# RWKV scan in two directions: PSUM banks of outputs and inverse levels, order of the outputs, queues of the inverse's loads

## Chip, cores and metric

The kernel runs on one core of one Trainium2 chip. The metric is the device time of one execution in microseconds (us), the median of three runs.

## The reference

The whole kernel computes two blocks of a network over 1024 tokens of width 1024 in float32. The part at issue is the RWKV mixer of the first block: a recurrence over the tokens for 8 heads of 64 channels, run once forwards and once backwards, the two results added.

```python
def rwkv7_scan(r, decay, k, v, kk, b, reverse):
    ...
    def step(S, inp):
        r_t, w_t, k_t, v_t, kk_t, b_t = inp
        sa = jnp.einsum('bhij,bhj->bhi', S, -kk_t)
        S = (S * w_t[:, :, None, :] + sa[..., None] * b_t[:, :, None, :]
             + v_t[..., None] * k_t[:, :, None, :])
        return S, jnp.einsum('bhij,bhj->bhi', S, r_t)
    ...
    _, y = lax.scan(step, S0, xs, reverse=reverse)
    return jnp.moveaxis(y, 0, 1)

def rwkv7_mixer(...):
    ...
    y = (rwkv7_scan(r_h, heads(decay[:, :, 0]), k_h, v_h, kk, b_h, False)
         + rwkv7_scan(r_h, heads(decay[:, :, 1]), k_h, v_h, kk, b_h, True))
    ...
```

## The kernel before

The scan takes the 1024 tokens in 16 chunks of 64, both directions at once (d = 0 from the first chunk on, d = 1 from the last), so that 8 lanes (4 pairs of heads in each direction) go through one step of the loop over `u`. Inside a chunk the recurrence becomes matrix products: gram matrices NM and MM, the inverse of a unit triangular 64x64 matrix (XT), the chunk's U, the new state S, and the outputs ("yy"). Three chunks are in flight: step u takes chunk u through state and outputs, brings the inverse of chunk m = u+1 from 16x16 blocks to 64x64 in two levels ("p4", "l4", then "p5", "l5"), and makes gram matrices, transposes and the 16x16 inverses of chunk n = u+2. The 16x16 inverses are a forward substitution on VectorE, of 30 dependent operations at the end of each step; their input N16 and their result go through DRAM, on SyncE's queue: store of NM, sixteen loads of N16, store of Z16, eight loads into ZZ. Every second step also makes the cumulative sums of the decay ("cum") on TensorE and their exponentials on ScalarE. Each direction has four of the eight PSUM banks (numbers 4d to 4d+3), and the order of the waits on these banks, on VectorE's results and on the loads sets the order of the work; `self.fb` and `self.hb` read a bank or half of one.

Of the kernel before, what the change touches and what calls it, by code (L numbers as in the profile page):

```python
# [10 lines left out]
ALU = mybir.AluOpType  # L11
# [200 lines left out]
class Kernel:  # L212
    def __init__(self, nc, ins, out):
        self.nc, self.i, self.out = nc, ins, out
        self.counters = []
        self.pe = self.engine("pe", nc.tensor)
        self.act = self.engine("act", nc.scalar)
        self.dve = self.engine("dve", nc.vector)
        self.pool = self.engine("pool", nc.gpsimd)
        self.sp = self.engine("sp", nc.sync)  # L220
        self.engines = (self.pe, self.act, self.dve, self.pool, self.sp)
        self.t_misc, self.t_h, self.t_st, self.t_in = (self.transfer(n) for n in ("t_misc", "t_h", "t_st", "t_in"))
        self.t_n, self.t_z, self.t_keep = (self.transfer(n) for n in ("t_n", "t_z", "t_keep"))
        self.t_k, self.t_r = ([self.transfer(f"{n}{k}") for k in range(8)] for n in ("t_k", "t_r"))
        self.t_b = [self.transfer(f"t_b{k}") for k in range(4)]
        self.t_lat = [self.transfer(f"t_lat{k}") for k in range(2)]
        self.t_x = [self.transfer(f"t_x{k}") for k in range(3)]
        self.t_a = [self.transfer(f"t_a{k}") for k in range(4)]
        self.t_w = [self.transfer(f"t_w{n}") for n in range(2)]
        self.t_d = [self.transfer(f"t_d{n}") for n in range(2)]  # L230
        self.t_out = [self.transfer(f"t_out{n}") for n in range(2)]
        self.ps = nc.alloc_psum_tensor("ps", [PART, 8, HALF], F32)
        self.room, self.made, self.also = 0, 0, {}
        self.dram = {}
        for n, shape in (("h", (NBLK, PART, D)), ("rows", (4, D)), ("la", (NBLK, PART, 512)), ("sg", (2, NBLK + 1, PART, RW)), ("lo", (3, PART, TOK)),
                         ("nd", (2, LANES, PART, CH)), ("zd", (2, 8, 4, 2, 2, 16, 16)), ("v", (PART, 4, TOK)), ("y_gla", (PART, 4, TOK)),
                         ("rpb", (HEADS, RPB_R, GRID, PART))):
            self.dram[n] = nc.dram_tensor(f"{n}_dram", shape, F32, kind="Internal").ap()
# [1078 lines left out]
    def rwkv_scan_sp(self):  # L1317
# [8 lines left out]
        for n in range(NSUB):  # L1326
# [14 lines left out]
            sp.wait_ge(self.t_z["out", n])  # L1341
            if n >= 2:
                sp.wait_ge(pe["l4", n - 2, 1], dve["zz", n - 2, 1])
            for k in range(8):
                sp.e.dma_start(self.ZZ[n % 2][16 * k:16 * k + 16, :, :, :, 16 * (k % 4):16 * (k % 4) + 16].rearrange("i x d w c -> i (x d w) c"),
                               zd[n % 2, k].rearrange("x d w i c -> i (x d w) c")).then_inc(*self.t_z.one("in", n))
        self.meet(sp, "rwkv_scan")

    def hb(self, d, b, at=0):
# [25 lines left out]
    def rwkv_scan_pe(self):  # L1375
# [10 lines left out]
        for u in range(-2, NSUB):  # L1386
            n, m = u + 2, u + 1
            if u >= 0:
                tok = [w[0] // CH for w in self.gla_where(u // 2, u % 2)]
                S, XT, AR, BKT, MM, NM = self.S[u % 2], self.XT[u % 2], self.AR[u % 3], self.BKT[u % 3], self.MM[u % 3], self.NM[u % 3]  # L1390
                v = lambda l, H: self.VT[H, tok[l // 4], l % 4, :]
                for d in range(2):
                    pe.wait_ge(dve["scaled", u, d])
                    if u % 2 and (u + 3) // 2 < NBLK:
                        pe.wait_ge(act["Ei", (u + 3) // 2, d])
                    elif u:
                        pe.wait_ge(act["U", u - 1, d])
                    self.heads_pe(d, 2, CH, 0, ((lambda l, H: MM[H, l, 0, :], v), (lambda l, H: AR[H, l, 0, :], lambda l, H: S[H, l, :])), "rh", u, d)
            if n < NSUB:
                AR_n = self.AR[n % 3]  # L1400
# [12 lines left out]
            if u >= 0:  # L1413
                for d in range(2):
                    pe.wait_ge(act["U", u, d])
                    if u:
                        pe.wait_ge(dve["y", u - 1, d])
                    self.heads_pe(d, 3, CH, 0, ((lambda l, H: BKT[H, l, 1, :], v), (lambda l, H: BKT[H, l, 0, :], lambda l, H: self.U[H, l, :])), "ss", u, d)
            if u >= 0:
                for d in range(2):  # L1420
                    pe.wait_ge(dve["S", u, d])
                    self.heads_pe(d, 3, CH, 0, ((lambda l, H: S[H, l, :], lambda l, H: AR[H, l, 1, :]), (v, lambda l, H: MM[H, l, 1, :]),
                                                (lambda l, H: self.U[H, l, :], lambda l, H: NM[H, l, 1, :])), "yy", u, d)
            if n < NSUB:
                for d in range(2):
                    pe.wait_ge(dve["nm", n, d])
# [5 lines left out]
                    tr.then_inc(*pe.one("tr", n, d))  # L1432
            if 0 <= m < NSUB:
                NM_m, ZZ, ZZ2 = self.NM[m % 3], self.ZZ[m % 2], self.ZZ2
                pe.wait_ge(self.t_z["in", m])
                for d in range(2):
                    if n < NSUB:
                        pe.wait_ge(act["BKT", n, d])
                    else:
                        pe.wait_ge(dve["xt", u, d])  # L1440
                    self.heads_pe(d, 0, CH, 0, ((lambda l, H: NM_m[H, l, 0, :], lambda l, H: ZZ[H, l % 4, l // 4, 0, :]),), "p4", m, d)
            if 0 <= m < NSUB:
                for d in range(2):
                    pe.wait_ge(dve["t4", m, d])
                    if n < NSUB:
                        pe.wait_ge(dve["mm", n, d])
                    for x in range(4):
                        for H in H01:
                            pe.e.matmul(ps[H, 4 * d + 1, x * PART:x * PART + CH], ZZ[H, x, d, 1, :], self.T[H, 4 * d + x, :], start=True, stop=True)
                            mm = pe.e.matmul(ps[H, 4 * d + 1, x * PART + CH:(x + 1) * PART], self.T[H, 4 * d + x, :], ZZ[H, x, d, 1, :],  # L1450
                                             start=True, stop=True)
                    mm.then_inc(*pe.one("l4", m, d))
            if u % 2 == 0 and (u + 4) // 2 < NBLK:
# [5 lines left out]
            if 0 <= m < NSUB:  # L1459
                for d in range(2):  # L1460
                    pe.wait_ge(dve["zz", m, d])
                    self.heads_pe(d, 0, CH, 0, ((lambda l, H: NM_m[H, l, 0, :], lambda l, H: ZZ2[H, l, 0, :]),), "p5", m, d)
                for d in range(2):
                    pe.wait_ge(dve["t5", m, d])
                    self.heads_pe(d, 1, CH, 0, ((lambda l, H: self.T[H, l, :], lambda l, H: ZZ2[H, l, 1, :]),), "l5", m, d)
        self.meet(pe, "rwkv_scan")

    def rwkv_scan_act(self):
        pe, act, dve, ps = self.pe, self.act, self.dve, self.ps
# [17 lines left out]
        for u in range(-2, NSUB):  # L1487
            if u >= 0:
# [3 lines left out]
                for d in range(2):  # L1492
                    act.wait_ge(pe["uu", u, d])
                    act.e.activation(self.U[:, L[d]], self.hb(d, 2, 256), ACTF.Copy).then_inc(*act.one("U", u, d))
            if u + 2 < NSUB:
                for d in range(2):
                    act.wait_ge(pe["tr", u + 2, d])
# [36 lines left out]
    def rwkv_scan_dve(self):  # L1534
# [28 lines left out]
        for u in range(-2, NSUB):  # L1563
# [6 lines left out]
            if n < NSUB:  # L1570
                for w, to, name in ((0, self.NM[n % 3], "nm"), (1, self.MM[n % 3], "mm")):
                    for d in range(2):
                        dve.wait_ge(pe[("gb", "gk")[w], n, d])
                        dve.e.tensor_tensor(to[:, L[d]].rearrange("p l a b -> p l (a b)"), self.fb(d, w),
                                            rep(self.gram_mask[:, d].rearrange("p a b -> p (a b)"), 4), ALU.mult).then_inc(*dve.one(name, n, d))
            if u >= 0:
                for d in range(2):
                    tok = self.gla_where(u // 2, u % 2)[d][0]
                    yv = self.B[:, 0:4, tok:tok + CH]
                    dve.wait_ge(pe["yy", u, d])  # L1580
                    dve.e.tensor_tensor(yv, yv, self.hb(d, 3), ALU.add).then_inc(*dve.one("y", u, d))
            if u + 3 < NSUB:
                products(u + 3)
            if u >= 0 and m < NSUB:
                for d in range(2):
                    dve.e.tensor_tensor(Sn[:, L[d]], Sn[:, L[d]], rep_last(self.F[m % 3][:, L[d]], CH), ALU.mult).then_inc(*dve.one("scaled", m, d))
            if 0 <= m < NSUB:
                for d in range(2):
                    dve.wait_ge(pe["p4", m, d])
                    dve.e.tensor_tensor(self.T[:, L[d]], self.hb(d, 0), rep(self.lev_mask[:, 0, d], 4), ALU.mult).then_inc(*dve.one("t4", m, d))  # L1590
            if 0 <= m < NSUB:
                for d in range(2):
                    dve.wait_ge(pe["l4", m, d])
                    dve.e.tensor_tensor(self.ZZ2[:, L[d]], self.ZZ[m % 2][:, :, d],
                                        self.fb(d, 1).rearrange("p l (w c) -> p l w c", w=2), ALU.subtract).then_inc(*dve.one("zz", m, d))
                for d in range(2):
                    dve.wait_ge(pe["p5", m, d])
                    dve.e.tensor_tensor(self.T[:, L[d]], self.hb(d, 0), rep(self.lev_mask[:, 1, d], 4), ALU.mult).then_inc(*dve.one("t5", m, d))
                for d in range(2):
                    dve.wait_ge(pe["l5", m, d])  # L1600
                    dve.e.tensor_tensor(self.XT[m % 2][:, L[d]], self.ZZ2[:, L[d], 1], self.hb(d, 1), ALU.subtract).then_inc(*dve.one("xt", m, d))
            if n < NSUB:
                self.substitute_dve(n)
        self.meet(dve, "rwkv_scan")
# [1406 lines left out]
```

## Time and profile before

| | before |
|---|---|
| median of three runs, us | 3775.36 (3765.24 to 3780.02) |
| the profiled execution's own time, us | 3766.57 |
| its span in the profile, us | 3765.3 |
| PE busy, us (share of the span) | 3310.5 (88%) |
| DVE busy | 2288.5 (61%) |
| ACT busy | 988.5 (26%) |
| the scan, from 757 to 1235 us: length | 478.00 |
| PE, DVE, ACT busy in the scan, us | 373.25, 317.46, 74.14 |
| granted TensorE clock in the scan, share of full | 0.91 |

PE is TensorE's matmuls, DVE VectorE, ACT ScalarE, SP SyncE; "SPq" is SyncE issuing DMA transfers. In a row of the timeline the first number is the start in us from the span's start, the second the length; what stands in brackets is the idle time of the engine just before, and the instruction that ended it. L1362 is the line of `heads_pe`, through which most of the scan's matmuls go.

### The profile page before, as it was taken

To read this page: it belongs to the slowest core of one execution; us is meant where nothing else is said; L and a number is where in the kernel's file an instruction comes from. 1 tells how busy PE (TensorE), PEld (TensorE's weight loads), DVE (VectorE), ACT (ScalarE), POOL (GpSimd) and SP (SyncE) were. 2 spreads that over 40 slices of the span, in tenths; PEclk is the share of its full clock that TensorE was granted. 3 is DMA by queue.
4 is the path that set the end of the run, shared out by engine and by line. 5 is a ranking of instruction groups with operands and counts; after the bars stand their busy time and mean duration, and the time that the engine had idled before them with its cause. 6 is when DMAs were issued, how large, how long until landed. Compare 5 with 4: busy or idle time off the path is not lost.

```text
span 3765.3 us, 56674 instructions
## 1 busy us (share of the span) xinstructions
PE 3310.5 (88%) x24667; PEld 2740.1 (73%) x24667; DVE 2288.5 (61%) x3161; ACT 988.5 (26%) x1464; POOL 367.6 (10%) x202
## 2 busy tenths in 40 slices
PE   7988798568787699999999987998888989999997
PEld 5777686367777477888888766885776768888885
DVE  5758565447776444444444466897555566666666
ACT  4543142121110222111111244112455221211212
POOL 2510043000000300000000021000001011111110
PEclk9988698589998799999999999998999989999999
DMA  4410154111211212111111202113001011111111
GB/s 136 131 31 11 43 171 125 50 41 29 37 33 24 99 56 62 51 51 43 42 51 51 95 29 68 51 44 93 1 1 53 23 43 45 56 45 45 56 45 62
DMA packets 261824, 209.29 MB, mean 56 GB/s; under 512 B 87000, under 2 KB 223975, under 8 KB 260935
## 3 DMA queue, kind: packets, MB, share of 16 engines
q1 hardware_dynamic: 247751, 180.50, 16.3%
q10 hardware_dynamic: 13824, 25.17, 2.2%
q8 instruction: 193, 3.16, 0.4%
q14 instruction: 56, 0.46, 0.0%
HBM read 172.84 MB, written 30.95 MB: 54 GB/s over the span
## 4 chain that ended last, share of the span: by engine, by line
PE 70%; DVE 17%; ACT 5%; DMA 2%; SPq 2%; issue 2%; POOL 2%; DVEq 0%; ACTq 0%; POOLq 0%
PE ps L1925 22%; PE ps L1940 15%; PE ps L1788 5%; PE ps L617 4%; PE ps L619 4%; PE ps L618 4%; PE ps L1362 2%; PE ps L2673 2%; DVE Yc L2550 2%; DVE s_Z L1531 2%; DVE s_tmp L1530 2%; PE ps L2649 2%; SPq L1336 1%; PE ps L672 1%; PE ps L2659 1%
## 5 line engine op out<-in xcount | busy, mean ns | idle before, releaser
L2967 DVE TENSOR_TENSOR H<-H,ps 128x1024 f32<-128x1024 f32 x256 | 312.7, 1221 | 181.4 <-PE ps L1940 174.6
L2090 DVE TENSOR_TENSOR fsum<-fsum,ps 128x1024 f32<-128x1024 f32 x168 | 205.2, 1221 | 312.5 <-PE ps L1940 310.4
L1940 PE MATMUL ps<-dh,hh 128*128 128x512 f32 x864 | 340.7, 394 | 20.3 <-DVE hl L1905 14.3
L1940 PE MATMUL ps<-dl,hh 128*128 128x512 f32 x864 | 339.1, 392 | 0.0
L1940 PE MATMUL ps<-dh,hl 128*128 128x512 f32 x864 | 338.9, 392 | 0.0
L1925 PE MATMUL ps<-hn_h,uh 128*128 128x512 f32 x704 | 276.4, 393 | 7.0 <-DVE ul L1629 4.6
L1925 PE MATMUL ps<-hn_h,ul 128*128 128x512 f32 x704 | 276.0, 392 | 0.0
L1925 PE MATMUL ps<-hn_l,uh 128*128 128x512 f32 x704 | 276.0, 392 | 0.0
L1925 PE MATMUL ps<-hx_h,uh 128*128 128x512 f32 x512 | 201.6, 394 | 7.8 <-DVE hx_l L1905 5.3
L1940 PEld LDWEIGHTS ps<-dh,hh 128*128 128x128 f32 x864 | 163.8, 190 | 58.1 <-DVE hl L1905 15.9
L1925 PE MATMUL ps<-hx_l,uh 128*128 128x512 f32 x512 | 201.3, 393 | 0.0
L1925 PE MATMUL ps<-hx_h,ul 128*128 128x512 f32 x512 | 201.1, 393 | 0.0
L1940 PEld LDWEIGHTS ps<-dh,hl 128*128 128x128 f32 x864 | 163.7, 189 | 34.4
L1940 PEld LDWEIGHTS ps<-dl,hh 128*128 128x128 f32 x864 | 164.0, 190 | 33.6
L1925 PEld LDWEIGHTS ps<-hn_h,uh 128*128 128x128 f32 x704 | 133.4, 189 | 35.3 <-DVE ul L1629 5.0
L2550 DVE SCALAR_TENSOR_TENSOR Yc<-cp,cols,Yc 128x1024 f32<-128x1024 f32 x120 | 154.2, 1285 | 4.3
L2300 POOL TENSOR_TENSOR a_x<-a_x,a_t 128x512 f32<-128x512 f32 x84 | 127.1, 1513 | 283.7 <-ACT a_t L2289 281.2
L1925 PEld LDWEIGHTS ps<-hn_l,uh 128*128 128x128 f32 x704 | 133.4, 189 | 27.7
L1925 PEld LDWEIGHTS ps<-hn_h,ul 128*128 128x128 f32 x704 | 133.3, 189 | 27.7
L2937 POOL TENSOR_TENSOR dw<-dw,g_row 128x1024 f32<-128x1024 f32 x32 | 78.7, 2461 | 708.7 <-DMA dw<-in_w_mlp_dram 708.7
L617 PE MATMUL ps<-hx_h,cw 128*128 128x512 f32 x320 | 129.9, 406 | 18.1 <-DVE cw L597 8.4
L2946 ACT ACTIVATE relu<-ps 128x1024 f32<-128x1024 f32 x32 | 32.9, 1029 | 403.9 <-PE ps L1925 403.9
(474 smaller groups left out, 7670.0 us busy)
## 6 DMA issues: line engine op xcount, KB each, us to landing
aw<-in_w_ada_dram ACTq DMA_DIRECT2D x96, 256.0 KB, 2.9
uw<-in_w_mlp_dram SPq DMA_DIRECT2D x32, 512.0 KB, 4.3
dw<-in_w_mlp_dram SPq DMA_DIRECT2D x32, 512.0 KB, 5.2
uw<-in_ffn_gate_dram SPq DMA_DIRECT2D x22, 512.0 KB, 4.0
uw<-in_ffn_up_dram SPq DMA_DIRECT2D x22, 512.0 KB, 5.4
dw<-in_ffn_down_dram SPq DMA_DIRECT2D x22, 512.0 KB, 6.0
cw<-in_w_in_dram SPq DMA_DIRECT2D x20, 512.0 KB, 3.9
o_w<-in_w_out_dram SPq DMA_DIRECT2D x16, 512.0 KB, 13.2
```

The source lines that it names most:

```text
L617: pe.e.matmul(ps[0:m, 2 * (j % 2) + h, :], wh[:, k, :], xh, start=(k == 0), stop=False)
L618: pe.e.matmul(ps[0:m, 2 * (j % 2) + h, :], wh[:, k, :], xl, start=False, stop=False)
L619: mm = pe.e.matmul(ps[0:m, 2 * (j % 2) + h, :], wl[:, k, :], xh, start=False, stop=(k == kc - 1))
L1362: mm = pe.e.matmul(self.ps[H, 4 * d + b, at_x:at_x + r.shape[-1]], lhsT(4 * d + x, H), r, start=(n == 0), stop=(n == len(terms) - 1))
L1788: mm = pe.e.matmul(self.ps[:, 2 * (t % 2) + hf, :], x[a](k), w[b](k)[:, half(hf)], start=(n == 0 and m == 0), stop=(n == len(order) - 1 an ...
L1925: mm = pe.e.matmul(ps[:, 2 * pair + h, :], w[:, col], x[h][v][:, k, :], start=(k == 0 and m == 0), stop=(k == DC - 1 and m == 2))
L1940: mm = pe.e.matmul(ps[:, 2 * pair + hf, :], v[s][:, blk(t)], w[:, half(hf)], start=(m == 0), stop=(m == 2))
L2090: return dve.c.tensor_tensor(f, f, new, ALU.add) if g else dve.c.tensor_copy(f, new)
L2300: pool.c.tensor_tensor(acc[:], acc[:], self.a_t[who][:], ALU.add).then_inc(*pool.one("ada", q, who))
L2550: dve.c.scalar_tensor_tensor(out=o, in0=x[:, w:w + TOK], scalar=self.col("dw", n + 4 * w), in1=o, op0=ALU.mult, op1=ALU.add) \
L2937: pool.e.tensor_tensor(w, w, self.g2_row[:], ALU.mult).then_inc(*pool.one("m", "dw", g))
L2967: return dve.c.tensor_tensor(h, h, self.ps[:, 4 + 2 * (t % 2):6 + 2 * (t % 2), :], ALU.add)
```

## The change

The outputs "yy" go to bank 2 instead of bank 3, which the state's product "ss" uses; they no longer wait for VectorE's state update. Those of the first direction follow "ss", those of the second direction come after level four's first product "p4" of the next chunk, and VectorE adds them after it has masked that product. "p4" and "p5" go to bank 1 instead of 0, "l4" to bank 0 instead of 1, "l5" to the second half of bank 1; the waits follow the banks. Of the eight loads of ZZ in each step, the odd ones are issued by ScalarE, after its copies of U, and have a counter of their own; the even ones stay with SyncE.

```diff
--- before.py
+++ after.py
@@ -224,6 +224,7 @@
         self.t_k, self.t_r = ([self.transfer(f"{n}{k}") for k in range(8)] for n in ("t_k", "t_r"))
         self.t_b = [self.transfer(f"t_b{k}") for k in range(4)]
         self.t_lat = [self.transfer(f"t_lat{k}") for k in range(2)]
+        self.t_zb = self.transfer("t_zb")
         self.t_x = [self.transfer(f"t_x{k}") for k in range(3)]
         self.t_a = [self.transfer(f"t_a{k}") for k in range(4)]
         self.t_w = [self.transfer(f"t_w{n}") for n in range(2)]
@@ -1341,9 +1342,7 @@
             sp.wait_ge(self.t_z["out", n])
             if n >= 2:
                 sp.wait_ge(pe["l4", n - 2, 1], dve["zz", n - 2, 1])
-            for k in range(8):
-                sp.e.dma_start(self.ZZ[n % 2][16 * k:16 * k + 16, :, :, :, 16 * (k % 4):16 * (k % 4) + 16].rearrange("i x d w c -> i (x d w) c"),
-                               zd[n % 2, k].rearrange("x d w i c -> i (x d w) c")).then_inc(*self.t_z.one("in", n))
+            self.inverse_back(sp, self.t_z, n, range(0, 8, 2))
         self.meet(sp, "rwkv_scan")
 
     def hb(self, d, b, at=0):
@@ -1393,8 +1392,8 @@
                     pe.wait_ge(dve["scaled", u, d])
                     if u % 2 and (u + 3) // 2 < NBLK:
                         pe.wait_ge(act["Ei", (u + 3) // 2, d])
-                    elif u:
-                        pe.wait_ge(act["U", u - 1, d])
+                    if u:
+                        pe.wait_ge(act["U", u - 1, d], dve["y", u - 1, d])
                     self.heads_pe(d, 2, CH, 0, ((lambda l, H: MM[H, l, 0, :], v), (lambda l, H: AR[H, l, 0, :], lambda l, H: S[H, l, :])), "rh", u, d)
             if n < NSUB:
                 AR_n = self.AR[n % 3]
@@ -1416,11 +1415,12 @@
                     if u:
                         pe.wait_ge(dve["y", u - 1, d])
                     self.heads_pe(d, 3, CH, 0, ((lambda l, H: BKT[H, l, 1, :], v), (lambda l, H: BKT[H, l, 0, :], lambda l, H: self.U[H, l, :])), "ss", u, d)
+            def outputs(d):
+                self.heads_pe(d, 2, CH, 0, ((lambda l, H: S[H, l, :], lambda l, H: AR[H, l, 1, :]), (v, lambda l, H: MM[H, l, 1, :]),
+                                            (lambda l, H: self.U[H, l, :], lambda l, H: NM[H, l, 1, :])), "yy", u, d)
+
             if u >= 0:
-                for d in range(2):
-                    pe.wait_ge(dve["S", u, d])
-                    self.heads_pe(d, 3, CH, 0, ((lambda l, H: S[H, l, :], lambda l, H: AR[H, l, 1, :]), (v, lambda l, H: MM[H, l, 1, :]),
-                                                (lambda l, H: self.U[H, l, :], lambda l, H: NM[H, l, 1, :])), "yy", u, d)
+                outputs(0)
             if n < NSUB:
                 for d in range(2):
                     pe.wait_ge(dve["nm", n, d])
@@ -1432,22 +1432,24 @@
                     tr.then_inc(*pe.one("tr", n, d))
             if 0 <= m < NSUB:
                 NM_m, ZZ, ZZ2 = self.NM[m % 3], self.ZZ[m % 2], self.ZZ2
-                pe.wait_ge(self.t_z["in", m])
+                pe.wait_ge(self.t_z["in", m], self.t_zb["in", m])
                 for d in range(2):
                     if n < NSUB:
-                        pe.wait_ge(act["BKT", n, d])
+                        pe.wait_ge(dve["mm", n, d])
                     else:
                         pe.wait_ge(dve["xt", u, d])
-                    self.heads_pe(d, 0, CH, 0, ((lambda l, H: NM_m[H, l, 0, :], lambda l, H: ZZ[H, l % 4, l // 4, 0, :]),), "p4", m, d)
+                    self.heads_pe(d, 1, CH, 0, ((lambda l, H: NM_m[H, l, 0, :], lambda l, H: ZZ[H, l % 4, l // 4, 0, :]),), "p4", m, d)
+            if u >= 0:
+                outputs(1)
             if 0 <= m < NSUB:
                 for d in range(2):
                     pe.wait_ge(dve["t4", m, d])
                     if n < NSUB:
-                        pe.wait_ge(dve["mm", n, d])
+                        pe.wait_ge(act["BKT", n, d])
                     for x in range(4):
                         for H in H01:
-                            pe.e.matmul(ps[H, 4 * d + 1, x * PART:x * PART + CH], ZZ[H, x, d, 1, :], self.T[H, 4 * d + x, :], start=True, stop=True)
-                            mm = pe.e.matmul(ps[H, 4 * d + 1, x * PART + CH:(x + 1) * PART], self.T[H, 4 * d + x, :], ZZ[H, x, d, 1, :],
+                            pe.e.matmul(ps[H, 4 * d, x * PART:x * PART + CH], ZZ[H, x, d, 1, :], self.T[H, 4 * d + x, :], start=True, stop=True)
+                            mm = pe.e.matmul(ps[H, 4 * d, x * PART + CH:(x + 1) * PART], self.T[H, 4 * d + x, :], ZZ[H, x, d, 1, :],
                                              start=True, stop=True)
                     mm.then_inc(*pe.one("l4", m, d))
             if u % 2 == 0 and (u + 4) // 2 < NBLK:
@@ -1459,11 +1461,18 @@
             if 0 <= m < NSUB:
                 for d in range(2):
                     pe.wait_ge(dve["zz", m, d])
-                    self.heads_pe(d, 0, CH, 0, ((lambda l, H: NM_m[H, l, 0, :], lambda l, H: ZZ2[H, l, 0, :]),), "p5", m, d)
+                    self.heads_pe(d, 1, CH, 0, ((lambda l, H: NM_m[H, l, 0, :], lambda l, H: ZZ2[H, l, 0, :]),), "p5", m, d)
                 for d in range(2):
                     pe.wait_ge(dve["t5", m, d])
-                    self.heads_pe(d, 1, CH, 0, ((lambda l, H: self.T[H, l, :], lambda l, H: ZZ2[H, l, 1, :]),), "l5", m, d)
+                    self.heads_pe(d, 1, CH, 256, ((lambda l, H: self.T[H, l, :], lambda l, H: ZZ2[H, l, 1, :]),), "l5", m, d)
         self.meet(pe, "rwkv_scan")
+
+    def inverse_back(self, eng, counter, n, ks):
+
+        zd = self.dram["zd"]
+        for k in ks:
+            eng.e.dma_start(self.ZZ[n % 2][16 * k:16 * k + 16, :, :, :, 16 * (k % 4):16 * (k % 4) + 16].rearrange("i x d w c -> i (x d w) c"),
+                            zd[n % 2, k].rearrange("x d w i c -> i (x d w) c")).then_inc(*counter.one("in", n))
 
     def rwkv_scan_act(self):
         pe, act, dve, ps = self.pe, self.act, self.dve, self.ps
@@ -1492,6 +1501,11 @@
                 for d in range(2):
                     act.wait_ge(pe["uu", u, d])
                     act.e.activation(self.U[:, L[d]], self.hb(d, 2, 256), ACTF.Copy).then_inc(*act.one("U", u, d))
+            if 0 <= u + 1 < NSUB:
+                act.wait_ge(self.t_z["out", u + 1])
+                if u >= 1:
+                    act.wait_ge(pe["l4", u - 1, 1], dve["zz", u - 1, 1])
+                self.inverse_back(act, self.t_zb, u + 1, range(1, 8, 2))
             if u + 2 < NSUB:
                 for d in range(2):
                     act.wait_ge(pe["tr", u + 2, d])
@@ -1573,32 +1587,37 @@
                         dve.wait_ge(pe[("gb", "gk")[w], n, d])
                         dve.e.tensor_tensor(to[:, L[d]].rearrange("p l a b -> p l (a b)"), self.fb(d, w),
                                             rep(self.gram_mask[:, d].rearrange("p a b -> p (a b)"), 4), ALU.mult).then_inc(*dve.one(name, n, d))
+            def outputs(d):
+                tok = self.gla_where(u // 2, u % 2)[d][0]
+                yv = self.B[:, 0:4, tok:tok + CH]
+                dve.wait_ge(pe["yy", u, d])
+                dve.e.tensor_tensor(yv, yv, self.hb(d, 2), ALU.add).then_inc(*dve.one("y", u, d))
+
             if u >= 0:
-                for d in range(2):
-                    tok = self.gla_where(u // 2, u % 2)[d][0]
-                    yv = self.B[:, 0:4, tok:tok + CH]
-                    dve.wait_ge(pe["yy", u, d])
-                    dve.e.tensor_tensor(yv, yv, self.hb(d, 3), ALU.add).then_inc(*dve.one("y", u, d))
+                outputs(0)
             if u + 3 < NSUB:
                 products(u + 3)
             if u >= 0 and m < NSUB:
+                dve.wait_ge(dve["S", u, 1])
                 for d in range(2):
                     dve.e.tensor_tensor(Sn[:, L[d]], Sn[:, L[d]], rep_last(self.F[m % 3][:, L[d]], CH), ALU.mult).then_inc(*dve.one("scaled", m, d))
             if 0 <= m < NSUB:
                 for d in range(2):
                     dve.wait_ge(pe["p4", m, d])
-                    dve.e.tensor_tensor(self.T[:, L[d]], self.hb(d, 0), rep(self.lev_mask[:, 0, d], 4), ALU.mult).then_inc(*dve.one("t4", m, d))
+                    dve.e.tensor_tensor(self.T[:, L[d]], self.hb(d, 1), rep(self.lev_mask[:, 0, d], 4), ALU.mult).then_inc(*dve.one("t4", m, d))
+            if u >= 0:
+                outputs(1)
             if 0 <= m < NSUB:
                 for d in range(2):
                     dve.wait_ge(pe["l4", m, d])
                     dve.e.tensor_tensor(self.ZZ2[:, L[d]], self.ZZ[m % 2][:, :, d],
-                                        self.fb(d, 1).rearrange("p l (w c) -> p l w c", w=2), ALU.subtract).then_inc(*dve.one("zz", m, d))
+                                        self.fb(d, 0).rearrange("p l (w c) -> p l w c", w=2), ALU.subtract).then_inc(*dve.one("zz", m, d))
                 for d in range(2):
                     dve.wait_ge(pe["p5", m, d])
-                    dve.e.tensor_tensor(self.T[:, L[d]], self.hb(d, 0), rep(self.lev_mask[:, 1, d], 4), ALU.mult).then_inc(*dve.one("t5", m, d))
+                    dve.e.tensor_tensor(self.T[:, L[d]], self.hb(d, 1), rep(self.lev_mask[:, 1, d], 4), ALU.mult).then_inc(*dve.one("t5", m, d))
                 for d in range(2):
                     dve.wait_ge(pe["l5", m, d])
-                    dve.e.tensor_tensor(self.XT[m % 2][:, L[d]], self.ZZ2[:, L[d], 1], self.hb(d, 1), ALU.subtract).then_inc(*dve.one("xt", m, d))
+                    dve.e.tensor_tensor(self.XT[m % 2][:, L[d]], self.ZZ2[:, L[d], 1], self.hb(d, 1, 256), ALU.subtract).then_inc(*dve.one("xt", m, d))
             if n < NSUB:
                 self.substitute_dve(n)
         self.meet(dve, "rwkv_scan")
```

## Rows read from the trace of the kernel before

**Rows 1.** The chain that ended last: start, us, what.

```profile
1077.72 3.06 PE ps L1362 x94
...
1104.33 4.61 PE ps L1362 x94
```

**Rows 2.** Timeline of PE and DVE, one step without sums and one with.

```profile
1077.72 0.33 PE L1362 MATMUL ps<-s_AR,s_S 64*64 64x64 f32 x2 [1.83 <-DVE s_S L1569]
...
1094.62 0.41 DVE L1517 COPY s_Z<-eye 32x512 f32<-32x512 f32 x1 [2.14 <-DMA s_N<-nd_dram]
...
1109.09 0.42 DVE L1581 TENSOR_TENSOR B<-B,ps 128x256 f32<-128x256 f32 x1 [1.75 <-PE ps L1362]
1110.03 0.17 DVE L1555 TENSOR_TENSOR s_F<-s_last,s_Ei 128x4 f32<-128x4 f32 x1 [0.51 <-PE ps L1430]
```

**Rows 3.** Timeline of SyncE's DMA issues, the step without sums.

```profile
1079.30 4.14 SPq L1345 DMA_DIRECT2D s_ZZ<-zd_dram  x8
...
1087.34 5.97 SPq L1336 DMA_DIRECT2D s_N<-nd_dram  x16
```

## The prediction

> The change acts only inside the RWKV scan, 478 us of the 3765.3 us span, whose steps come in pairs of about 55 us: one step that ends in the cumulative sums of the decay, and one without. In both, VectorE's substitution (about 9.3 us) must follow everything else, so what counts is how early it starts.
>
> Step without sums: VectorE has nothing left to do for 2.14 us and waits for the sixteen small tiles of N [rows 2]. They come late because SyncE's queue first issues eight loads of the inverse, 4.14 us, before it can store NM and issue the sixteen [rows 3]. With four of the eight on ScalarE's queue, which is idle then, that chain moves forward by about 2.05 us. VectorE's own work also ends earlier, so I count 2.0 us.
>
> Step with sums: after the state update TensorE makes both directions' outputs in one run, 4.61 us (3.06 us in the other step) [rows 1], because bank 3 has to be emptied first; TensorE idles 1.83 us for that [rows 2]. VectorE then waits 1.75 us for the outputs and 0.51 us for the transposes behind them [rows 2]. With bank 2 the first direction's outputs fall into the substitution and the transposes move up: 2.26 us of waits go, and the second 0.42 us addition moves later. Against it, the second direction's outputs (half of 3.06 to 4.61 us, 1.5 to 2.3 us [rows 1]) now stand between the two products of level four, where the earlier arrival of the inverse hides about half. Net about 1.5 us.
>
> Sum: 3.5 us a pair, about 7.5 pairs, 26 us off 3775.36 us: 3749 us.
>
> The strongest way to slower: the two queues do not issue side by side, so the loads come no earlier, while the second outputs lengthen level four by 1.5 us and delay ScalarE's copies; about 1 us a step, 3791 us.
>
> I forecast 3749 us, between 3730 and 3768; faster by over 0.5% 0.70, within 0.5% 0.23, slower 0.07.

## The result and the profile after

The changed kernel is slower.

| | before | after |
|---|---|---|
| median, us | 3775.36 (7 runs, 3762.77 to 3780.02) | 3804.77 (7 runs, 3787.47 to 3814.49) |
| ratio, 95% interval | | 1.0088 [1.0062, 1.0114] |
| span of the profiled execution, us | 3765.3 | 3803.5 |
| one step of the scan, us (mean of 15) | 27.2 | 29.8 |

The length of a step is read from the copy that ends the substitution, once in each of 16 steps. The view of the tile s_Z gives its duration (min/median/max ns) and its first and last start; first before, then after:

```profile
L1532 DVE COPY s_Z<-s_Z x16: 577/578/604, 802.9 to 1210.6; 32x512 f32<-32x512 f32 x16
```

```profile
L1546 DVE COPY s_Z<-s_Z x16: 578/592/616, 799.1 to 1246.5; 32x512 f32<-32x512 f32 x16
```

From the first to the last of these copies it took 407.7 us before and 447.4 us after: 39.7 us more in 15 steps. The spans of these two executions differ by 38.2 us, so their whole difference lies in the scan.

What VectorE waited for in the scan: us in total, how often, the longest. Before (790 to 1205 us):

```profile
DVE s_T L1598 <- PE ps L1362: 25.1, 15, 3.6
DVE s_ZZ L1594 <- PE ps L1450: 23.9, 30, 1.8
DVE B L1581 <- PE ps L1362: 16.3, 15, 1.8
DVE s_Z L1517 <- DMA s_N<-nd_dram: 14.7, 9, 4.6
DVE s_F L1555 <- PE ps L1430: 7.5, 14, 0.7
```

After (790 to 1240 us):

```profile
DVE s_F L1569 <- PE ps L1361: 66.1, 13, 6.4
DVE s_ZZ L1613 <- PE ps L1452: 31.3, 30, 1.5
DVE s_T L1617 <- PE ps L1361: 27.6, 17, 4.4
DVE s_Z L1531 <- DMA s_N<-nd_dram: 5.5, 3, 4.1
...
DVE B L1594 <- PE ps L1361: 1.1, 1, 1.1
```

Three waits shrank: those for the outputs (B, 16.3 to 1.1 us), for the tiles of N16 (14.7 to 5.5 us), and for the transposes (7.5 to 0.3 us). How much of that is the change's own gain cannot be read here, as VectorE now also comes later to these places. A new wait of 66.1 us is larger than all three gains together. It stands before s_F, the first of the six operations of `products`, and what ends it is no longer a transpose (L1430) but a product of `heads_pe` (L1361).

Which one, the chain that ended last shows. Here is a step with sums (start, us, what), from the end of one substitution to the start of the next:

```profile
1072.55 0.60 DVE s_Z L1546
...
1073.18 1.92 DMA zd_dram<-s_Z
...
1077.92 1.85 DMA s_ZZ<-zd_dram
1079.77 0.27 issue
1080.04 3.60 PE ps L1361 x80
1083.63 0.02 issue
1083.65 0.17 DVE s_F L1569
...
1085.36 0.66 DVE s_S L1603 x2
1086.02 0.35 DVE s_T L1607
...
1086.41 0.48 PE ps L1451 x4
...
1090.14 4.47 PE ps L1370 x16
...
1097.50 0.42 DVE s_Z L1531
```

The inverse lands, TensorE makes level four's first product and the second direction's outputs in one run (80 rows), and only then do VectorE's products of the second direction start, with the scaling of the state, the mask of level four and level four behind them. The step with sums took 24.35 us outside the substitution (1073.15 to 1097.50).

The rows of the timeline of VectorE and of SyncE's queue in the same step. (In the kernel before, the products waited 0.51 us in a step with sums, and that for the transposes [rows 2]; the eight loads took 4.14 us to issue in a step without sums [rows 3].)

```profile
1076.64 0.17 DVE L1569 TENSOR_TENSOR s_F<-s_last,s_Ei 128x4 f32<-128x4 f32 x1
...
1083.65 0.17 DVE L1569 TENSOR_TENSOR s_F<-s_last,s_Ei 128x4 f32<-128x4 f32 x1 [5.31 <-PE ps L1361]
```

```profile
1075.12 3.25 SPq L1474 DMA_DIRECT2D s_ZZ<-zd_dram  x4
...
1083.53 5.75 SPq L1337 DMA_DIRECT2D s_N<-nd_dram  x16
```

The first direction's products start at once (1076.64), the second's wait 5.31 us. The four loads on ScalarE's queue took 3.29 us here, from 1075.12 us as well. In the code, `products(n)` writes `AR[n % 3]` and waits for `pe["yy", n - 3, d]`: AR has three buffers, and the products of chunk u+3 overwrite the one that the outputs of chunk u still read. Before, those outputs were done when VectorE came to its products, and the wait cost nothing.

Both traces hold a step without this wait. In step 13 of the loop there is no chunk u+3, so no products: outside the substitution that step took 16.62 us before (1185.24 to 1201.86) and 13.53 us after (1224.26 to 1237.79). It is the one step with outputs that became shorter; the 13 steps with both took 19.2 to 24.4 us after and 15.9 to 20.8 us before.

### The profile page after: what moved, and what is told of

It reads as the page before. It is cut to its first block, busy times and chain, and to the rows that moved or that the text cites. A ratio compares the mean times of both kernels' runs of the same rounds, so it can differ in the third digit from the quotient of the medians.

```text
span 3803.5 us, 56719 instructions
## 1 busy us (share of the span) xinstructions
PE 3330.2 (88%) x24667; PEld 2757.9 (73%) x24667; DVE 2284.7 (60%) x3161; ACT 987.4 (26%) x1464; POOL 367.3 (10%) x202
## 3 DMA queue, kind: packets, MB, share of 16 engines
q1 hardware_dynamic: 230343, 179.45, 15.9%
## 4 chain that ended last, share of the span: by engine, by line
PE 70%; DVE 17%; ACT 5%; DMA 3%; issue 2%; POOL 2%; SPq 1%; DVEq 0%; ACTq 0%; POOLq 0%
PE ps L1944 21%; PE ps L1959 15%; PE ps L1807 5%; PE ps L618 4%; PE ps L619 4%; PE ps L620 4%; PE ps L1361 2%; PE ps L2692 2%; DVE Yc L2569 2%; DVE s_Z L1545 2%; DVE s_tmp L1544 2%; PE ps L2668 2%; PE ps L673 1%; PE ps L2678 1%; DMA s_ZZ<-zd_dram 1%
```

## Experiments

Three causes were put against each other: the ring of three AR buffers (theory 1), TensorE at the lower of its two clock levels in the outputs and level four (theory 2), and the issue of loads on ScalarE's queue or the new banks (theory 3). The second had something to show. The windows of the changed kernel (us, then busy us and instructions of PE, PEld, DVE, ACT, POOL; then the granted clock as a share of 2.4 GHz, DMA share, GB/s) say 1.2 GHz for level four, 1086.4 to 1090.1 us, where the kernel before had 2.4 GHz (1087.1 to 1089.4 us):

```profile
1080.00:1083.70 3.70, 3.58 (x80) 3.42 (x80) 0.04 (x1) 0.00 (x0) 0.00 (x0) 0.71 0.76 209
1083.70:1086.40 2.70, 0.00 (x0) 0.00 (x0) 2.67 (x10) 0.00 (x0) 0.00 (x0) 0.50 0.10 9
1086.40:1090.10 3.70, 3.69 (x65) 3.57 (x65) 1.30 (x3) 0.00 (x0) 0.00 (x0) 0.50 0.12 11
```

```profile
1087.10:1089.40 2.30, 2.24 (x72) 2.19 (x72) 1.19 (x4) 0.00 (x0) 0.00 (x0) 1.00 0.06 5
```

The three kernels ran on one chip beside the kernel before, which took 3772.63 us there.

### A fourth AR buffer

```diff
-self.AR, self.MM, self.BKT = ([sb(n, ...) for k in range(3)] for n in ("s_AR", "s_MM", "s_BKT"))
+self.AR, self.MM, self.BKT = ([sb(n, ...) for k in range(c)] for n, c in (("s_AR", 4), ("s_MM", 3), ("s_BKT", 2)))
...
-                if n >= 3:
-                    dve.wait_ge(pe["yy", n - 3, d])
+                if n >= 4:
+                    dve.wait_ge(pe["yy", n - 4, d])
```

(and the indices of AR modulo 4, of BKT modulo 2; no wait in the program is for a free BKT buffer.)

> The changed kernel with a fourth AR buffer (and two BKT buffers instead of three, to make the room), so that the products of chunk u+3 no longer overwrite what the outputs of chunk u still read. Theory 1, the second direction's products wait for its outputs, which now stand behind the loads of the inverse: VectorE's wait at the first product (66 us in 14 steps) falls under 8 us, a step falls from 29.8 us to about 25.5 us, and the time to about 3745 us (3735 to 3765), below the kernel before. Theory 2, the loss is TensorE at 1.2 GHz in the outputs and level four (3.7 us instead of 2.2 us for level four): the wait moves elsewhere, level four still takes about 3.7 us, and the time stays above 3785 us.

Measured: 3750.24 us, ratio to the kernel before 0.9942 [0.9923, 0.9961]. The wait is gone. VectorE's waits in the scan (790 to 1190 us), and the copy that gives the step, 388.3 us in 15 steps, 25.9 us each:

```profile
DVE s_T L1617 <- PE ps L1361: 25.6, 15, 3.6
DVE B L1594 <- PE ps L1361: 20.0, 12, 2.4
DVE s_ZZ L1613 <- PE ps L1452: 13.2, 30, 1.1
DVE s_T L1607 <- PE ps L1361: 7.9, 14, 2.1
...
DVE s_F L1569 <- PE ps L1430: 0.3, 1, 0.3
```

```profile
L1546 DVE COPY s_Z<-s_Z x16: 578/600/614, 796.6 to 1184.9; 32x512 f32<-32x512 f32 x16
```

Theory 1 holds: the products' wait fell from 66.4 us to 0.3 us without any change to TensorE's work or its order. This run does not separate it from theory 2, though: level four also ran faster here (median 218 ns for a product, 311 ns in the changed kernel, below), and VectorE's wait for it fell from 31.3 to 13.2 us. The next run separates them. A part of the wait, 18.9 us, came back as a longer wait for the second direction's outputs themselves (B, from 1.1 to 20.0 us), which still stand behind the loads.

### The second outputs back beside the first

```diff
             if u >= 0:
                 outputs(0)
+                outputs(1)
...
-            if u >= 0:
-                outputs(1)
```

(the same on VectorE; three AR buffers, banks and queues as in the change.)

> The changed kernel with the second direction's outputs put back right behind the first's, on TensorE and on VectorE; bank 2, the other banks of the levels and the two queues stay. Theory 1, the place behind the loads is what costs: the wait at the first product falls under 8 us, and the time to about 3742 us (3730 to 3765). Theory 2, the clock costs and the outputs are only a small part of level four: the time falls by the outputs' own 1.5 us a step at most, to about 3780 us. Theory 3, the two queues or the banks do the harm: it stays near 3805 us.

Measured: 3742.32 us, ratio to the kernel before 0.9923 [0.9898, 0.9949]. The step took 25.8 us (386.5 us in 15). The waits of VectorE (790 to 1190 us):

```profile
DVE s_ZZ L1611 <- PE ps L1451: 34.5, 30, 1.8
...
DVE s_F L1568 <- PE ps L1431: 0.3, 1, 0.3
```

Theory 1 again, now with level four as slow as in the changed kernel; theory 3 falls, since the two queues and the new banks are in this kernel. Theory 2 falls as the main cause. Level four's products (min/median/max ns) ran as slowly here as in the changed kernel; first the changed kernel, then this one, then the one with four AR buffers:

```profile
L1451 PE MATMUL ps<-s_T,s_ZZ x512: 218/311/366, 806.8 to 1258.2; 64*64 64x64 f32 x171
```

```profile
L1450 PE MATMUL ps<-s_T,s_ZZ x512: 218/311/367, 810.2 to 1199.9; 64*64 64x64 f32 x171
```

```profile
L1451 PE MATMUL ps<-s_T,s_ZZ x512: 218/218/337, 804.4 to 1197.0; 64*64 64x64 f32 x171
```

The kernel with this slow level four (VectorE waits 34.5 us for it, more than the 31.3 us after the change) has the lowest median of all, though its interval overlaps that of the kernel with four AR buffers. From 790 to 1185 us its granted clock was 0.90, that of the kernel before 0.93, of the changed kernel 0.86, with four AR buffers 0.92.

### All eight loads on SyncE's queue

```diff
-            self.inverse_back(sp, self.t_z, n, range(0, 8, 2))
+            self.inverse_back(sp, self.t_z, n, range(8))
...
-                pe.wait_ge(self.t_z["in", m], self.t_zb["in", m])
+                pe.wait_ge(self.t_z["in", m])
...
-                self.inverse_back(act, self.t_zb, u + 1, range(1, 8, 2))
```

> The changed kernel with all eight loads of the inverse on SyncE's queue again; everything else stays. Theory 1, the loads stand on the path through level four's first product and the second outputs to the next products: the first product of level four starts about 2.2 us later in each of 14 steps (8.3 us after the store of the 16x16 inverses instead of 6.1 us), the wait at the first product grows to about 7 us a step, and the time is about 3835 us (3820 to 3850). Theory 2, the clock: about 3805 us, since the matrix products and their clock stay. Theory 3, issuing on ScalarE's queue does the harm: under 3795 us.

Measured: 3845.11 us, ratio to the kernel before 1.0189 [1.0172, 1.0206]; the step took 32.0 us (480.4 us in 15). VectorE's wait before the second direction's products grew to 93.5 us in 13 steps, 7.2 us a step (5.1 us in the changed kernel):

```profile
DVE s_F L1564 <- PE ps L1361: 93.5, 13, 8.1
```

Level four's first product started 7.1 to 8.4 us after the store of the 16x16 inverses, 5.4 to 7.1 us in the changed kernel. So the loads do stand on the path, as theory 1 has it, and the split over two queues is a gain inside this change that hides part of its loss. The small loads of N16 come sooner by it too: from the start of that store to the end of the issue of the last of the sixteen it was 13.3 us in the changed kernel (median of 15 steps), 15.3 us here and 15.5 us in the kernel before.

## Why the prediction was wrong

**What made the change slower.** The main cause is a buffer that has to come free, not a time of computing. AR is a ring of three buffers that VectorE's function `products` fills for a later chunk and that TensorE's outputs read. The second direction's outputs of chunk u were moved behind the loads of the next chunk's inverse; VectorE's products for chunk u+3 overwrite the AR buffer that these outputs read, since AR has three. So VectorE stood still before the second direction's products until the loads had landed and the outputs were made: 66.1 us in 13 steps, 5.1 us a step. Before, it waited 7.5 us in all at its products, and that for the transposes. With a fourth AR buffer the waits at the products were 0.3 us in all and the kernel took 3750.24 us (ratio to before 0.9942 [0.9923, 0.9961]); with the second outputs put back beside the first, and all else as changed, 3742.32 us (0.9923 [0.9898, 0.9949]). The changed kernel took 3804.77 us (1.0088 [1.0062, 1.0114]).

**Point by point.** The forecast was 3749 us, between 3730 and 3768 us.

- *VectorE's early start of the substitution is what counts in a step.* It does: a step grew by 2.65 us (39.7 us in 15), with the substitution (VectorE's 30 dependent operations at the end of each step) at 9.3 us in both kernels, and the spans by 38.2 us.
- *Half of the loads on ScalarE's queue moves the chain of the small tiles of N16 forward by about 2 us.* The mechanism was right. From the start of the store before the loads to the end of the issue of the last small tile it was 15.5 us before and 13.3 us after (medians of 15 steps), and 15.3 us when all eight loads were put back on one queue. The two queues issued side by side, four loads each from 1075.12 us on. In the step before the first outputs, where VectorE does not wait for AR, the time outside the substitution fell from 15.40 to 13.97 us; with one queue it was 15.73 us. Put back on one queue, the changed kernel took 3845.11 us (ratio to before 1.0189 [1.0172, 1.0206]). VectorE's own wait for the tiles fell from 14.7 to 5.5 us, but that alone shows nothing: with one queue it was 4.1 us, since VectorE came later still.
- *Bank 2 takes away the waits for the outputs and the transposes.* They fell from 23.8 us in the scan to 1.4 us, but in the changed kernel the AR wait covered them: with a fourth AR buffer VectorE waited 20.0 us for the second direction's outputs. What the bank gives shows with both outputs made together right after the state's product: from 790 to 1190 us VectorE's waits hold none for the outputs, and 0.3 us for the transposes.
- *Against this stand only the second direction's outputs, now between the two products of level four (the first of the two levels that bring the inverse from 16x16 blocks to 64x64), 1.5 to 2.3 us, half hidden: net 1.5 us a step with sums gained.* This step failed. It priced the moved outputs by their own duration and left out who waits for them. The condition stands in `products`, where chunk n waits for the outputs of chunk n-3, and it had cost nothing as long as the outputs came early. In one step with sums (substitution ended at 1073.15 us), they ended at 1083.63 us, 10.5 us after the end of the substitution; the second direction's products could have started at 1078.35 us, and started at 1083.65 us. The scaling of the state and the mask of level four stand behind them in VectorE's order, so everything moved.
- *The outputs take 4.61 us in a step with sums, because bank 3 has to be emptied first.* The reading was wrong. The wait for the bank lies ahead of that run and not in it, and it was 3.84 us in that step; the 1.83 us belong to the step without sums. The run of products (94 rows in the profile) was longer because the granted clock was lower, 0.63 against 1.00 (after the length of the stretch: busy us and number of instructions on PE, PEld, DVE, ACT and POOL, then the granted clock, DMA share, GB/s; in the kernel before):

```profile
1077.70:1080.80 3.10, 3.08 (x102) 3.08 (x103) 3.02 (x6) 0.00 (x0) 0.00 (x0) 1.00 0.27 53
1104.30:1108.90 4.60, 4.57 (x101) 4.57 (x102) 3.05 (x6) 0.00 (x0) 0.00 (x0) 0.63 0.30 44
```

  VectorE's wait for the outputs, 1.75 us there and 0.22 us in the step without sums, holds that clock too. So both terms hold the clock and not the bank alone; that is not what turned the gain into a loss.
- *The way to slower, two queues that do not issue side by side, 3791 us.* The direction came, not this way: the queues helped. The rival that happened was not among those named.
- *The sum, 26 us off.* The remaining terms were not far off once the AR wait was gone: with four AR buffers the kernel ran 0.58% faster than the one before, which is 22 us of 3772.63 us, and with the second outputs back beside the first 0.77%. But those are other kernels than the one forecast, and how their gain divides over the terms was not measured.

**A lesser effect.** In the same step TensorE waited 3.48 us for the loads and 2.80 us for the mask of level four, which came late, and ran level four at 1.2 GHz, in 3.7 us; in a step of the kernel before it had taken about 2.2 us at 2.4 GHz. The wait for level four grew by 7.4 us in the scan (23.9 to 31.3 us). How much of the 66.1 us is the lower clock under the outputs was not measured apart; where level four's first product and the second outputs ran at the full clock (2.70 us for their 80 rows from 1140.98 us on), VectorE still waited 3.01 us. The clock is not the main cause: with the second outputs back beside the first, level four's products had the same median of 311 ns, and that kernel was faster than the one before.

**The repeated gap, and the issue of the loads.** A gap of 3.0 to 6.4 us stood before the same operation in each of 13 steps, and a fourth buffer took it away. The Trainium skill (Perfetto Trace Analysis, section Optimization Strategy) says that the same gap repeated through a stretch, on the engine that should be saturated, can mean that there is not enough SBUF or PSUM for the next tile. The trace agrees as to the buffers; the gap stood on VectorE, busy 292.56 us from 790 to 1240 us, and not on the busier TensorE (343.62 us).

The Trainium skill (DMA: Bandwidth & Descriptors, section Issuing engines are not separate DMA queues) says that issuing from several engines saves only the time of issue, which is usually small beside the transfer. The trace agrees for one load: the median from issue to landing did not become shorter (1.9 us before, 2.0 and 2.2 us on the two queues after), and the median issue took 0.45 us. Eight issues in a row add up, though, to 3.7 to 5.1 us, and halving that was worth about 1% of this kernel (ratio to before 1.0189 with one queue, 1.0088 with two).

## What to carry to other kernels

Before moving a consumer later, list every write that waits for it to release its buffer, and price the move at the new time of that release, not at the consumer's own duration. A wait that costs nothing in the trace of before is still a condition: here the third buffer of AR was just enough. Either add a buffer together with the move, or leave the reader where it was; here both gave back the loss, and leaving it was no worse (ratio to before 0.9923 against 0.9942, with overlapping intervals).

## What was not expected of the hardware

The loads of 16 KB into sixteen partitions were issued side by side from SyncE and ScalarE without slowing each other to the rate of one queue: four took 1.78 to 1.93 us on SyncE in 11 of 16 steps and 2.75 to 3.25 us in the other five, while eight took 3.7 to 5.1 us on one queue.

The length of the wait just before does not tell at which clock TensorE's next products run. In the changed kernel the granted clock was 1.00 from 1080 to 1081 us, after 3.48 us without a product, and 0.50 from 1082 us on. In the step from 1140.98 us on it was 1.00 after a wait of 2.09 us, and 0.50 for level four after a wait of 2.80 us; in a step of the kernel before, it stayed at 1.00 after a wait of 3.23 us.
